# Attention of a decoder block: the order of copies, exponentials and score parts in groups three and four

**Profiler page.** How to read it: one execution, slowest core, us unless ns; L and a number is a source line. 1 busy time by engine, 2 the same in 40 slices (tenths; PEclk the granted TensorE clock), 3 DMA queues, 4 the chain that set the end, 5 groups by cost and what they waited for, 6 DMA issues and landing times.

```text
span 3218.9 us, 41806 instructions
## 1 busy us (share of the span) xinstructions
PE 3140.9 (98%) x15011; PEld 2615.5 (81%) x15011; DVE 1997.2 (62%) x3438; ACT 1311.9 (41%) x2194; POOL 842.6 (26%) x732
## 2 busy tenths in 40 slices
PE   8998999999999999999999999999999999999998
PEld 7876788888888888888887888888888888888887
DVE  6987258688808447699995862769767688510001
ACT  4546421633337431351112854128676168420112
POOL 3652200166675000011313520000212325111213
PEclk9998999999999999999999999999999999999999
DMA  7984856699893656635555046553555510445554
GB/s 235 301 273 159 297 187 210 213 295 288 288 299 120 243 207 212 221 144 192 191 193 189 14 183 224 208 196 118 211 195 196 201 67 21 183 167 193 195 196 177
DMA packets 178672, 635.96 MB, mean 198 GB/s; under 512 B 11373, under 2 KB 96921, under 8 KB 116920
## 3 DMA queue, kind: packets, MB, share of 16 engines
q1 hardware_dynamic: 164160, 583.05, 52.1%
q10 hardware_dynamic: 14328, 50.42, 4.0%
HBM read 474.04 MB, written 159.38 MB: 197 GB/s over the span
## 4 chain that ended last, share of the span: by engine, by line
PE 62%; ACT 3%; issue 2%; DVE 1%; POOL 0%; ACTq 0%; POOLq 0%; DVEq 0%
PE PS L2079 15%; PE PS L2014 11%; PE PS L2016 11%; PE PS L2015 11%; PE PS L2265 2%; PE PS L2129 1%; PE PS L2130 1%; PE PS L2024 1%; ACT probs L1126 1%; PE PS L2037 1%; PE PS L2287 1%; PE PS L2038 1%; PE PS L2039 1%; PE PS L2288 1%; PE PS L2315 1%
## 5 line engine op out<-in xcount | busy, mean ns | idle before, releaser
L2079 PE MATMUL PS<-WS,HT 128*128 128x512 f32 x2088 | 482.0, 390 | 3.9 <-POOL WS L621 3.9
L2079 PEld LDWEIGHTS PS<-WS,HT 128*128 128x128 f32 x2088 | 392.7, 188 | 86.3 <-issue 4.7
L1557 DVE TENSOR_SCALAR_CACHE_REDUCE flags<-W,cand 128x640 uint8<-128x640 f32 (+9 forms) x272 | 372.6, 1370 | 35.6 <-DVE cand L1592 27.8
L2014 PE MATMUL PS<-HF,WS 128*128 128x512 f32 x1008 | 392.3, 389 | 1.2 <-POOL WS L621 1.0
L2016 PE MATMUL PS<-HF,WS 128*128 128x512 f32 x1008 | 392.1, 389 | 0.0
L2015 PE MATMUL PS<-HF,WS 128*128 128x512 f32 x1008 | 392.1, 389 | 0.0
L621 POOL TENSOR_TENSOR WS<-RAW,WS 128x1024 fp32r<-128x1024 f32 x116 | 279.8, 2412 | 323.5 <-ACT WS L856 310.5
L775 POOL TENSOR_TENSOR TMP<-TMP 128x512 f32<-128x512 f32 x88 | 116.0, 1318 | 793.3 <-ACT TMP L1248 793.2
L2014 PE MATMUL PS<-HT,WS 128*128 128x512 f32 x816 | 320.9, 393 | 0.6 <-DVE HT L1372 0.3
L2016 PE MATMUL PS<-HT,WS 128*128 128x512 f32 x816 | 317.8, 389 | 0.0
L2015 PE MATMUL PS<-HT,WS 128*128 128x512 f32 x816 | 317.5, 389 | 0.0
(11 more groups left out here) (318 smaller groups left out, 6469.9 us busy)
## 6 DMA issues: line engine op xcount, KB each, us to landing
WS<-split_weights_scratch SPq DMA_DIRECT2D x234, 1024.0 KB, 4.8
split_weights_scratch<-WS SPq DMA_DIRECT2D x116, 1024.0 KB, 5.0
W<-split_weights_scratch SPq DMA_DIRECT2D x114, 1024.0 KB, 4.8
RAW<-in_w_in SPq DMA_DIRECT2D x34, 512.0 KB, 6.0
RAW<-in_w_ffn_gate SPq DMA_DIRECT2D x22, 512.0 KB, 6.3
RAW<-in_w_ffn_up SPq DMA_DIRECT2D x22, 512.0 KB, 6.3
RAW<-in_w_ffn_down SPq DMA_DIRECT2D x22, 512.0 KB, 5.7
gate_b_scratch<-TMP ACTq DMA_DIRECT2D x32, 256.0 KB, 5.2
```

The source lines that it names most:

```text
L1557: step(nc.vector.tensor_scalar(flags[:, 0:n], keys(g, t, 0, n), cand[:, t:t + 1].bitcast(f32), 0.0, op, ALU.add, accum_out=count[:, t:t + 1]))
L2014: mm(PS[:, bank, :], wh, src[:, 0, k, :], start=k == 0, stop=False)
L2079: ins = mm(PS[:, 2 * t + half, :], lhs, split(c, w_part)[:, half * 512:(half + 1) * 512], start=first and part == 0 and w_part == 0, stop= ...
```

**Old kernel.**

- median of 3 runs: 3222.63 us (3219.35 to 3223.58)
- the profiled execution: 3220.71 us, span 3218.9 us
- TensorE matmul busy: 3140.9 us, 98% of the span
- VectorE busy: 1997.2 us, 62%
- ScalarE busy: 1311.9 us, 41%
- mean granted clock of TensorE: 0.992

**Computes.**

```python
        _, idx = lax.top_k(score, topk)
        k_sel = gather(k, idx)
        v_sel = gather(v, idx)
        att = jnp.einsum('bqhd,bqkd->bhqk', qb, k_sel).astype(jnp.float32) * (HEAD_DIM ** -0.5)
        dist = (t[None, :, None] - idx).astype(jnp.float32)
        att = att - slopes[None, :, None, None] * dist[:, None]
        valid = (idx <= t[None, :, None])[:, None]
        att = jnp.where(valid, att, -jnp.inf)
        p = jax.nn.softmax(att, axis=-1).astype(v.dtype)
        return jnp.einsum('bhqk,bqkd->bqhd', p, v_sel)
```

**Patch.** Two places. In `woven`, in groups three and four, the cut for head 1 moves by one where more than one unit stood behind the first score part: one unit fewer stands there and one more behind the last part. This is so only where head 1 has 4 units. In ScalarE's program, in the same groups, where head 1 has more than one unit, the exponential of the first half of head 1 is issued ahead of the copy of the last unit, and no longer after it.

```diff
@@ woven(g, i, e, lag, at)
             cut = [len(ks) * v // n for v in range(n + 1)]
+            if halved(g) and e and cut[1] > 1:
+                cut[1] -= 1
             return [(v, ks[cut[v]:cut[v + 1]]) for v in range(n)]
@@ ScalarE, phase C
                         for e in range(2):
                             banks = at[i - lag, e] if i >= lag else range(0)
+                            first_half_early = halved(g) and e == 1 and len(banks) > 1 and i < PAIRS
                             for u, k in enumerate(banks):
+                                if first_half_early and k == banks[-1]:
+                                    tiles = RT * g + i // (HEADS // 2) + 1
+                                    act.wait_ge(s_masked, part(g, i, 1, parts_of(g) - 1) + 1)
+                                    exponential(i, 1, 0, half_tiles(tiles))
                                 w = table[k][2] * 2 * P
                                 act.wait_ge(pt_psum, PT_BASE[g] + k + 1)
...
-                            if i < PAIRS:
+                            if i < PAIRS and not first_half_early:
```

**Estimate beforehand.** TensorE was taken as nearly always busy (121.3 of 130 us in group three, 82.7 of 85 in group four). Pair losses of +6 us, less about 1.5 us from earlier exponentials, gave +4.5 us: 3227 us, range 3216 to 3239.

**Effect.** New time over old: 1.0024, so close to no change.

The kernel with the change takes 3229.16 us (median of 12 runs, 3227.49 to 3233.73), the kernel before 3222.64 us in the runs beside it (12 runs, 3219.35 to 3223.94). The ratio is 1.0024, with a 95% interval of 1.0017 to 1.0031: slower by 6.5 us or 0.24%.

What follows compares the result with a forecast made beforehand.

Steps and rivals of the forecast that it cites:

- The moved exponential starts at most 0.15 us earlier: Groups three and four, ScalarE: the exponential needs the last score part's minimum, so the new order brings it forward 0 to 0.15 us.
- The copy is 1.1 to 1.5 us later, and the mask slides: ScalarE's last copy starts about 1.1 to 1.5 us later; VectorE's subtraction and the next pair's first mask slide behind it.
- Two-unit pairs at 0.4 us each, 0.7 at most: Pairs whose head 1 has two units: up to 0.7 us lost each, summed as 8 pairs at 0.4 us.
- VectorE's 18% of idle time: VectorE's slack in group three (16% in group four), claimed to absorb part of the delay.
- Three-unit pairs at 0.2 us each: The pairs with neither two nor four units: 0 to 0.3 us lost each, summed as 15 pairs at 0.2 us.
- Four-unit pairs at zero, and 1.5 us back elsewhere: Group four's seven 4-unit pairs: exponential 0.5 us earlier, one transpose about as much later, near zero; earlier exponentials return 1.5 us.
- The sum: Both attentions: 8 pairs at 0.4, 15 at 0.2, 7 at 0, +6 us, less about 1.5 us: +4.5 us.
- The opposite outcome: VectorE's slack swallows late copies, some 20 pairs lose 0.4 us less on the exponential: 3215 us; faster by over 0.2%: 0.17.
- The forecast's ceiling of 9 to 20 us: TensorE's transposes in groups three and four: the most that earlier exponentials could return, from overlapping waits of 13.1 and 11.4 us.

**Why the prediction was right, and where its sizes were off.**

The prediction was a loss of 4.5 us to 3227 us, in a range of 3216 to 3239 us; the kernel became 6.5 us slower and took 3229.16 us. The way was the one described; that the sum came so close is in part luck, since its misses cancel (below).

**Main cause.** A pair is two heads of one row tile; a unit is a piece of up to two key tiles of its probabilities, which TensorE transposes, ScalarE copies and VectorE subtracts to get the low part. In the eight pairs of group three whose head 1 has two units, the moved exponential keeps the last unit's copy waiting, VectorE stands for that copy, and the next pair's first mask, which is behind it in VectorE's program and doesn't need it, comes about 1.5 us late against the minimum. These eight pairs take 68.1 us in place of 61.8 us, +6.3 us of the +7.2 us that both attentions gain in the traces. With the old order of copy and exponential put back in just these pairs the kernel took 3223.86 us (1.0003 of before). With the change left whole and VectorE's subtraction of that unit moved behind the next mask, it took 3224.28 us; the attention of group three took 135.6 us before, 143.4 with the change and 138.0 with this order.

The Trainium skill, in "PSUM — Partial Sum Buffer", section "Engine vs sequencer instructions", states that the queues of ScalarE and VectorE are strictly first in, first out. The trace agrees: with its copy not yet made, VectorE stood 1.58 us ahead of a subtraction with a mask behind it, and when the mask stood ahead in the program it started 0.56 us behind the minimum and no longer 2.27 us.

**The moved exponential starts at most 0.15 us earlier: right in two-unit pairs.** It needs the minimum of the last score part. In two-unit pairs it started 0.11 us after that minimum before and 0.12 us after it now. The copy that used to stand ahead of it fitted into the wait for the minimum and so cost nothing. In three-unit pairs it had started 0.12 to 0.66 us behind the minimum and now starts 0.12 us behind it, so up to 0.5 us are won there.

**The copy is 1.1 to 1.5 us later, and the mask slides: right.** The copy moved from 0.45 us ahead of the minimum to 1.06 us behind it, 1.51 us, and the next pair's first mask by 1.48 us.

**Two-unit pairs at 0.4 us each, 0.7 at most: the term that was too small.** Eight pairs were to cost 3.2 us and cost 6.3 us, 0.8 us each; in steady state a pair goes from 7.8 to 8.8 us. The estimate took VectorE's 18% of idle time as slack that absorbs part of the delay. It absorbed about a third: of the 1.5 us by which the mask slid, 1.0 us came through in a steady pair. The delayed mask became the chain: in the second row tile of group three the masks' share of it rose from 1.5% to 23.0%.

**Three-unit pairs at 0.2 us each: right in a steady pair.** Fifteen pairs were to cost 3.0 us. Thirteen of them cost 3.2 us: six in group three 0.2 us each, seven in group four 0.3 us each. The other two, the last pair of group three and the second pair of group four, became 0.5 and 1.1 us shorter, so all fifteen add 1.7 us in this trace.

**Four-unit pairs at zero, and 1.5 us back elsewhere: more came back, and in another place.** The two row tiles of 4-unit pairs, the last two of group four, became 2.3 us shorter, more than the 1.5 us that had been allowed for earlier exponentials anywhere. This gain needs both halves of the change. With the exponential moved alone those row tiles are 1.1 us longer than before, with the cut between the score parts moved alone 1.2 us longer. With both, the minimum is there before the last copy's turn, so the exponential can use its earlier place: in one such pair it started 9.21 us behind the pair's first mask in place of 10.75, which is 1.5 us earlier and not 0.5 as forecast. TensorE's wait for exponentials in group four then falls from 11.4 to 2.6 us (6.6 us with the move alone, 11.2 us with the cut alone), while its wait for low parts rises from 6.2 to 13.9 us.

**The sum.** The two-unit term was 3.1 us too small, while the three-unit pairs cost 1.3 us less and the four-unit pairs gave 2.5 us where the forecast had 1.5 us for all pairs. Another 1.7 us of the traces are in the first pair of each group, in which nothing was moved; their cause is open.

**The opposite outcome.** The forecast's way to a faster kernel, at 3215 us and so just below its own range, was that VectorE's slack would swallow the late copies and some 20 pairs would lose 0.4 us less on the exponential. In the two-unit pairs most of the delay was not swallowed until VectorE's own order was changed too, and the wait for exponentials in group three fell by only 1.5 us, from 13.1 to 11.6 us. The forecast's ceiling of 9 to 20 us for what earlier exponentials could return doesn't follow from its waits: those add up to 24.5 us in the two attentions, some 9 us of them before matmuls and 15 us before weight loads.

What was not tried: the move and the cut in the 4-unit pairs alone. The row tiles would put that at about 2.3 us faster, which is a sum of parts and no measurement.

**What to carry to other kernels.**

Before moving an instruction ahead of another on one engine, see what it waits for. If its input isn't there yet, it starts no sooner and what is behind it starts later, also on the engines that consume it in order. Don't take a consumer's idle time as slack unless its program has something else to run at that point: look at what stands behind the delayed instruction, and whether that is on the way to the next pair. Where one edit covers cases of different depth (here 2, 3 and 4 units), read each case apart, since the sign can differ.

**What the runs showed of the hardware that was not expected.**

The same order of work repeats closely in time within a stage, as far as six traces show it, one of each kernel: the second row tile of group three took 34.70 us in both kernels that move the exponential there and leave VectorE's order, and 31.33, 31.34 and 31.29 us in the three that don't move it. The second row tile of group four took 41.25 to 41.26 us in all four kernels with the move, and 39.92 us in the two without. Only the first row tile of a group scatters more (31.33 and 30.46 us, then 28.38, 27.91 and 27.94 us, in group three of the same five kernels), as the entry to the stage does. Whole runs scatter by some 6 us (3227.49 to 3233.73 after the change). So a difference of a few tenths of a microsecond past the first row tile could be read here from one trace of each kernel, though timed runs don't show it.

The two halves of the change, the moved exponential and the moved cut, don't add in the row tiles of 4-unit pairs: +1.1 us and +1.2 us apart, -2.3 us together.
